# Splitting the q/k projections of the stick-breaking heads straight out of PSUM, on ScalarE and VectorE

### What is the reference?

```python
def _stick_breaking(q, k, v):
    scale = SB_HEAD_DIM ** -0.5
    def block(args):
        qb, t0 = args
        z = jnp.einsum('bqhd,bkhd->bhqk', qb, k).astype(jnp.float32) * scale
        q_idx = t0 + jnp.arange(Q_BLOCK)
        strict = key_idx[None, :] < q_idx[:, None]
        log_1mb = jnp.where(strict, jax.nn.log_sigmoid(-z), 0.0)
        between = lax.cumsum(log_1mb, axis=3, reverse=True) - log_1mb
        w = jnp.where(strict, jnp.exp(jax.nn.log_sigmoid(z) + between), 0.0)
        return jnp.einsum('bhqk,bkhd->bqhd', w.astype(v.dtype), v)
```

### Which lines change?

The weights' columns are exchanged, so that q comes out on partitions 0 to 63 of the bank and k on 64 to 127. The copy to `kq`, the cast and GpSimd's subtraction are gone. ScalarE writes the high parts of q (scaled) and of k in two activations over 64 partitions each, straight from PSUM to where the scores read them; VectorE writes the low parts in two operations over 64 partitions each, reading PSUM again. One transfer per tile is left, which doubles q's high part. Queries are now (high, high) in `sb_ma` and (zero, low) in `sb_mb`: the product of low and low is left out, and the scores are still two matmuls over 128 partitions. The lower half of `sb_mb` is set to zero once. The eight pieces of a projection now take 7 of 10 steps (the first takes two pieces), one step later than before; bank 7 is free again for the next projection when VectorE has read it.

```diff
-SB_PROJECT = ((0, 2, 0), (0, 3, 10), (1, 0, 20), (1, 1, 30), (1, 2, 40))
+SB_PROJECT = ((0, 2, 1), (0, 3, 11), (1, 0, 21), (1, 1, 31), (1, 2, 41))
 SB_AT = {i: [(ahead, n, i - first) for ahead, n, first in SB_PROJECT if first <= i <= first + 8] for i in range(50)}
-SB_RAW, SB_HI = DC - 1, DC
-SB_SPLIT = (11, 12, 13, 14, 15, 16, 19, 20)
+SB_PART = {0: (0, 1), 1: (2,), 2: (3,), 3: (4,), 4: (5,), 5: (6,), 6: (7,)}
+SB_HI, SB_LO = 7, 8
+SB_SPLIT = (12, 13, 14, 15, 16, 17, 21, 22)
...
-                sb_q = sb("sb_q", [P, 2, S], F32R, a)
-                sb_ma, sb_mb = sb_q[:, 0], sb_q[:, 1]
+                sb_ma = sb("sb_ma", [P, S], F32R, a)
+                sb_mb = sb("sb_mb", [P, S], F32R, a)
                 sp_hi = sb("sp_hi", [P, 4, TQ], F32R, a)
-                kq = sb("kq", [P, TQ], F32, a)
             with ExitStack() as a:
...
-            def spread(h, n):
-                cols = slice(n % NT * TQ, (n % NT + 1) * TQ)
-                landed, before = sp_dup[n % 2], n // 2 * 48
-                sp.wait_ge(sp_top, h * NT + (n + 1))
-                sp.dma_start(sb_s[HD:P, cols].bitcast(F32), sb_ma[0:HD, cols].bitcast(F32)).then_inc(landed, 16)
-                sp.wait_ge(sp_rest, h * NT + (n + 1))
-                sp.dma_start(sb_s[0:HD, cols].bitcast(F32), sb_mb[0:HD, cols].bitcast(F32)).then_inc(landed, 16)
-                sp.wait_ge(landed, h * 96 + (before + 32))
-                sp.dma_start(sb_q[0:HD, :, cols].bitcast(F32), sb_q[HD:P, :, cols].bitcast(F32)).then_inc(landed, 16)
+            def double_q(h, n):
+                cols = slice(n * TQ, (n + 1) * TQ)
+                sp.wait_ge(sp_act, h * 8 + (2 * n + 1))
+                sp.dma_start(sb_ma[HD:P, cols].bitcast(F32), sb_ma[0:HD, cols].bitcast(F32)).then_inc(sp_dup[n % 2], 16)
 
...
                     if t == NT - 1 and more:
                         sp.wait_ge(sb_o, h * N_ST + (1 + SB_STEPS.index((NT - 1, 4, 0))))
                         load_v(h + 1, 0, 4)
-                        spread(h, NT + 1)
+                        double_q(h + 1, 1)
                         sp.wait_ge(sb_o, h * N_ST + (1 + N_ST))
                         load_v(h + 1, 4, SB)
                     sp.wait_ge(sb_acc, 1 + h * N_ST + (SB_LAST[t] + 1))
                     sp.dma_start(y_rows[t][:, :, bass.ts(h, HD)], acc[:, t % 2]).then_inc(sb_yout[t % 2], 16)
-                    if t < 2 or t == 2 and more:
-                        spread(h, t + 2)
+                    if t < 2:
+                        double_q(h, t + 2)
+                    elif t == 2 and more:
+                        double_q(h + 1, 0)
 
             load_v(0, 0, 4)
             load_v(0, 4, SB)
             for n in range(2):
-                spread(0, n)
+                double_q(0, n)
...
             def sb_scores(h, i):
                 t, kb, j0 = SB_STEPS[i % N_ST]
                 if kb == 0:
-                    pe.wait_ge(sp_dup[t % 2], h * 96 + 48 * (i // N_ST * 2 + t // 2 + 1))
+                    n = i // N_ST * NT + t + 1
+                    pe.wait_ge(sp_act, h * 8 + 2 * n)
+                    pe.wait_ge(sp_dve, h * 8 + 2 * n)
+                    pe.wait_ge(sp_dup[t % 2], h * 32 + 16 * (i // N_ST * 2 + t // 2 + 1))
...
             def sb_slot(h, i, more):
                 for ahead, n, at in SB_AT[i]:
-                    if at < DC and (more or not ahead):
+                    if at in SB_PART and (more or not ahead):
                         if at == 0:
-                            pe.wait_ge(sp_raw, h * NT + (ahead * NT + n))
-                        project(h + (C_SB + ahead), n, 7, sp_ps, (at,))
+                            k = ahead * NT + n
+                            pe.wait_ge(sp_act, h * 8 + 2 * k)
+                            pe.wait_ge(sp_dve, h * 8 + 2 * k)
+                        project(h + (C_SB + ahead), n, 7, sp_ps, SB_PART[at])
...
             pe.wait_ge(mm_ka, 4)
+            pe.wait_ge(sb_zero, 1)
...
-            def sb_raw(h, n, bank=7):
-                if n:
-                    act.wait_ge(sp_rest, h * NT + n)
+            def sb_stack_hi(h, n, k, bank=7):
+
+                cols = slice(n % NT * TQ, (n % NT + 1) * TQ)
                 act.wait_ge(sp_ps, h * NT + (n + 1))
-                nc.scalar.activation(kq[:], ps[:, bank, :], ACT.Copy, scale=kq_scale).then_inc(sp_raw, 1)
+                dst, src, scale = ((sb_ma[0:HD, cols], ps[0:HD, bank, :], HD ** -0.5), (sb_s[HD:P, cols], ps[HD:P, bank, :], 1.0))[k]
+                nc.scalar.activation(dst, src, ACT.Copy, scale=scale).then_inc(sp_act, 1)
 
             def sb_slot(h, i, more):
                 if 1 <= i and (more or i <= N_ST):
                 if 3 <= i and (more or i < N_ST + 3):
                     sb_exp_w(h, i - 3)
                 for ahead, n, at in SB_AT[i]:
-                    if at == SB_RAW and (more or not ahead):
-                        sb_raw(h, ahead * NT + n)
+                    if at == SB_HI and (more or not ahead):
+                        for k in range(2):
+                            sb_stack_hi(h, ahead * NT + n, k)
...
             act.wait_ge(trig_out, 32)
             for q in range(2):
                 act.wait_ge(vg_out[q], 1 + 32 * 4 * (N_V + N_G))
-            act.wait_ge(const_ok, 7)
             for n in range(2):
-                sb_raw(0, n, LEAD_BANK[n])
+                for k in range(2):
+                    sb_stack_hi(0, n, k, LEAD_BANK[n])
             for i in range(SB_LEAD):
                 sb_slot(0, i, True)
...
-            def sb_top(h, n):
+            def sb_stack_lo(h, n, k, bank=7):
 
                 cols = slice(n % NT * TQ, (n % NT + 1) * TQ)
-                dve.wait_ge(sp_raw, h * NT + (n + 1))
-                nc.vector.tensor_copy(sb_ma[:, cols], kq[:]).then_inc(sp_top, 1)
+                dve.wait_ge(sp_act, h * 8 + (2 * n + 2))
+                if k == 0:
+                    nc.vector.scalar_tensor_tensor(out=sb_mb[HD:P, cols], in0=ps[0:HD, bank, :], scalar=HD ** -0.5,
+                                                   in1=sb_ma[0:HD, cols].bitcast(F32), op0=ALU.mult, op1=ALU.subtract).then_inc(sp_dve, 1)
+                if k == 1:
+                    nc.vector.tensor_tensor(sb_s[0:HD, cols], ps[HD:P, bank, :], sb_s[HD:P, cols].bitcast(F32),
+                                            ALU.subtract).then_inc(sp_dve, 1)
 
             def sb_slot(h, i, more):
                 for ahead, n, at in SB_AT[i]:
-                    if at == SB_HI and (more or not ahead):
-                        sb_top(h, ahead * NT + n)
+                    if at == SB_LO and (more or not ahead):
+                        for k in range(2):
+                            sb_stack_lo(h, ahead * NT + n, k)
                 if i >= 5:
                     sb_add(h, i - 5)
                 if 1 <= i and (more or i <= N_ST):
                         split_lo(h + (C_SB + 1), NARROW, dc)
 
             dve.wait_ge(trig_out, 32)
+            nc.vector.memset(sb_mb[0:HD, :].bitcast(F32), 0.0).then_inc(sb_zero, 1)
             for n in range(2):
-                sb_top(0, n)
+                for k in range(2):
+                    sb_stack_lo(0, n, k, LEAD_BANK[n])
             for i in range(SB_LEAD):
                 sb_slot(0, i, True)
...
-            def sb_rest(h, n):
-
-                cols = slice(n % NT * TQ, (n % NT + 1) * TQ)
-                pool.wait_ge(sp_top, h * NT + (n + 1))
-                pool.sem_inc(pool_go, 1)
-                nc.gpsimd.tensor_tensor(sb_mb[:, cols], kq[:], sb_ma[:, cols].bitcast(F32), ALU.subtract).then_inc(sp_rest, 1)
-
-            def stick(h, more):
+            with pool.Fori(0, SB_H) as h:
                 for i in range(N_ST):
-                    for ahead, n, at in SB_AT[i + 1]:
-                        if at == SB_HI and (more or not ahead):
-                            sb_rest(h, ahead * NT + n)
                     j0 = SB_STEPS[i % N_ST][2]
                     pool.wait_ge(sb_hi, h * N_ST + (i + 1))
                     pool.sem_inc(pool_go, 1)
                     nc.gpsimd.tensor_tensor(ring_r[:, i % 4, j0 * P:], ring[:, i % 4, j0 * P:],
                                             sp_hi[:, i % 4, j0 * P:].bitcast(F32), ALU.subtract).then_inc(sb_lo, 1)
-
-            for n in range(2):
-                sb_rest(0, n)
-            with pool.Fori(0, SB_H - 1) as h:
-                stick(h, True)
-            stick(SB_H - 1, False)
...
-    def head(first, second, h):
-        return np.concatenate([part[n][:, h * HD:(h + 1) * HD] for n in (first, second)], axis=1)
+    def head(q, k, h):
+        return np.concatenate([part[q][:, h * HD:(h + 1) * HD], part[k][:, h * HD:(h + 1) * HD]], axis=1)
 
     narrow = [kv[:, c * P:(c + 1) * P] for c in range(4)]
-    narrow += [head("sb_k", "sb_q", h) for h in range(SB_H)]
+    narrow += [head("sb_q", "sb_k", h) for h in range(SB_H)]
```

More of the change, by code:

```diff
@@ L232, in build @@
         gsub_b = small[:, 64:128]
-        kq_scale = small[:, 62:63]
         lam_in = small[:, 128:256]
```

(8 more changed lines are left out.)

### Where does the old version spend its time?

One profiled execution on the slowest core, in us unless ns is written; L12 is line 12 of the kernel. 1 busy time (PEld: TensorE's weight loads), 2 busy tenths in 40 slices (PEclk: granted clock), 3 DMA queues, 4 the chain that ended last, 5 costly groups with the idle time before them and its releaser, 6 DMA issues.

```text
span 1846.6 us, 34070 instructions
## 1 busy us (share of the span) xinstructions
PE 1774.1 (96%) x11424; PEld 1520.2 (82%) x11424; DVE 1233.3 (67%) x2608; ACT 1040.7 (56%) x2314; POOL 666.8 (36%) x627
## 2 busy tenths in 40 slices
PE   6999999899999999999999999999799999999998
PEld 5999999878888888888888887777577667778886
DVE  7712888757777787877787854344577777755553
ACT  6421112257667676767676743344599999962221
POOL 0000000045555555555555621112257666750000
PEclk9999999999999999999999999999699999999999
DMA  7433223221212121212212113323731432136532
GB/s 226 119 74 113 69 68 113 70 49 33 52 28 54 28 60 28 51 28 51 47 33 51 32 48 115 112 87 111 155 75 46 88 73 50 35 113 228 179 133 76
DMA packets 128049, 147.91 MB, mean 80 GB/s; under 512 B 83536, under 2 KB 92368, under 8 KB 126544
## 3 DMA queue, kind: packets, MB, share of 16 engines
q1 hardware_dynamic: 126304, 140.91, 27.6%
q0 software_dynamic: 1648, 5.77, 1.1%
HBM read 87.92 MB, written 41.94 MB: 70 GB/s over the span
## 4 chain that ended last, share of the span: by engine, by line
PE 75%; DVE 8%; ACT 8%; issue 4%; POOL 3%; DMA 1%; SPq 0%; ACTq 0%; POOLq 0%; DVEq 0%
PE ps L701 10%; PE ps L687 6%; PE ps L657 6%; PE ps L658 5%; PE ps L659 5%; PE ps L640 4%; PE ps L642 4%; PE ps L641 4%; PE ps L899 3%; PE ps L901 3%; PE ps L900 3%; ACT p L1181 3%; PE ps L675 3%; PE ps L676 3%; PE ps L868 3%
## 5 line engine op out<-in xcount | busy, mean ns | idle before, releaser
L1681 POOL TENSOR_TENSOR ring_r<-ring,sp_hi 128x512 fp32r<-128x512 f32 (+1 forms) x320 | 360.7, 1127 | 281.0 <-DVE sp_hi L1442 281.0
L701 PEld LDWEIGHTS ps<-v,ring 128*128 128x128 f32 x2176 | 285.7, 191 | 22.8 <-issue 4.1
L701 PE MATMUL ps<-v,ring 128*128 128x65 f32 x2176 | 279.9, 268 | 0.2 <-DVE acc L1459 0.2
L1070 ACT ACTIVATE ring<-ps 128x512 f32<-128x512 f32 (+1 forms) x320 | 171.3, 535 | 184.1 <-PE ps L676 106.7
L640 PE MATMUL ps<-w_hl,ht_hi 128*128 128x256 f32 x768 | 212.9, 277 | 0.7 <-DVE w_hl L1284 0.6
L641 PE MATMUL ps<-w_hl,ht_hi 128*128 128x256 f32 x768 | 212.6, 277 | 0.0
L642 PE MATMUL ps<-w_hl,ht_lo 128*128 128x256 f32 x768 | 212.6, 277 | 0.0
L657 PE MATMUL ps<-ht_hi,w_hl 128*128 128x512 f32 x448 | 203.2, 454 | 1.8 <-ACT kq L1088 0.9
L1727 POOL TENSOR_TENSOR p<-p 128x1024 f32<-128x1024 f32 (+4 forms) x96 | 165.4, 1735 | 105.1 <-ACT p L1190 105.0
L1553 DVE TENSOR_REDUCE small<-ps 128x1 f32<-128x1024 f32 (+4 forms) x192 | 168.9, 906 | 50.0 <-PE ps L829 50.0
L1439 DVE SCALAR_TENSOR_TENSOR ring<-ring,ps 128x512 f32<-128x512 f32 (+1 forms) x320 | 191.4, 598 | 11.6 <-ACT ring L1075 8.8
(11 more groups left out here) (201 smaller groups left out, 3768.7 us busy)
## 6 DMA issues: line engine op xcount, KB each, us to landing
xb<-in_x SPq DMA_DIRECT2D x16, 512.0 KB, 3.9
gate_scr<-ring SPq DMA_DIRECT2D x64, 128.0 KB, 1.8
sb_s<-sb_q SPq DMA_DIRECT2D x64, 128.0 KB, 2.2
sb_q<-sb_q SPq DMA_DIRECT2D x32, 256.0 KB, 3.0
cs<-rot_scr SPq DMA_DIRECT2D x32, 256.0 KB, 4.2
gb<-gate_scr SPq DMA_DIRECT2D x16, 512.0 KB, 3.6
yb<-y_scr SPq DMA_DIRECT2D x16, 512.0 KB, 4.4
xr<-in_x SPq DMA_DIRECT2D x16, 512.0 KB, 4.2
```

The source lines that it names most:

```text
L701: mm = pe.matmul(ps[:, 4 + i % 2, j * (HD + 1):(j + 1) * (HD + 1)], ring[:, 4 + i % 2, j * P:(j + 1) * P], v1[:, kb, :], start=True, stop= ...
L1681: nc.gpsimd.tensor_tensor(ring_r[:, i % 4, j0 * P:], ring[:, i % 4, j0 * P:], sp_hi[:, i % 4, j0 * P:].bitcast(F32), ALU.subtract).then_in ...
```

### What were the times without the change?

| | |
|---|---|
| median of three executions | 1848.36 us (1848.27 to 1848.78) |
| profiled execution | 1848.36 us, span 1846.6 us |
| busy share of the span, TensorE matmul | 96% |
| VectorE / ScalarE / GpSimd | 67% / 56% / 36% |
| steps of the stick-breaking heads, from the span's start | about 385 to 1080 us |
| chain that ended last: TensorE, VectorE, ScalarE, GpSimd | 75%, 8%, 8%, 3% |
| a full-width step on VectorE (timeline): multiply, subtract, maximum, cast | 0.42, 0.42, 0.68, 0.43 us |
| the same on ScalarE: exp, log, exp | 0.60, 0.62, 0.60 us |
| the same on GpSimd: low part | 1.30 us |
| the same on TensorE (chain of waits): scores, sums, values | 0.47, 0.47, 0.84 us |

### What was predicted before the run?

TensorE, issuing back to back in the eight stick-breaking heads, was taken to bound the kernel. Stalls of +16 us, -6 for GpSimd waits and -2 at the lead-in made +8 us, 1856 us, range 1841 to 1870.

### What happened to the run time?

Change in run time: +1.2%.

The kernel after takes 1873.86 us (median of four, 1870.4 to 1875.21) where the kernel before takes 1848.57 us beside it: a ratio of 1.0119, 95% interval 1.0105 to 1.0134, which is 22.0 us slower. The ratio is taken over all 24 executions of the kernel after (1866.64 to 1875.34 us, median 1871.14), which is why it gives less than the 25.3 us between the two medians. The profiled execution took 1872.79 us, with a span of 1871.0 us, 24.4 us more than before.

What follows compares the result with a forecast made beforehand.

Steps and rivals of the forecast that it cites:

- the main term: In the stick-breaking heads: value matmuls wait for the accumulation that frees their bank, near 0.5 us, 32 times, 16 us.
- TensorE issues back to back in the heads: In the eight stick-breaking heads: one loop step lasts 2.53 us, or about 1.77 us of TensorE without a projection piece.
- No matmul goes away: Whole kernel: matmuls stay; GpSimd loses 32 subtractions, SyncE two of three transfers per block, off the path except at waits.
- Two copies of 0.59 us and two subtractions of 0.69 us: In the heads: ScalarE's copies take 1.2 us instead of 0.68; VectorE's subtractions out of PSUM add 0.75 us.
- The accumulation ends 4.0 us after the sums: After the copies' step: 0.6 + 1.2 + 1.4 + 0.84 us, against TensorE's need at 3.55 us; a stall near 0.5 us.
- Half of GpSimd's 12.4 us comes back: Where TensorE waits for GpSimd: half of 12.4 us of waits is taken back, minus 6 us in the sum.
- The lead-in gives back 2 us: At the lead-in: a chain of three transfers becomes one, about 2 us less.
- The strongest rival: Engine slack swallows 1.3 us of later VectorE work; GpSimd and lead-in waits go: about 1840 us; faster by over 0.2%: 0.27.
- The second rival: In the heads: three steps in ten without projection let TensorE run ahead, whatever the work; no chance was given.

### Why was the prediction wrong in size?

The main cause, shown: the accumulation that frees the bank of the value matmuls stands in VectorE's program behind the two low parts, which themselves wait for ScalarE. With only that order changed, and all work kept, the kernel took 1.0022 of the time before instead of 1.0119, and the period of a head (from a copy out of PSUM in one head to the same copy in the next) fell from 90.22 to 88.39 us, where it was 88.00 before. That is 14.6 of the 17.8 us that the eight heads had lost.

The step that failed is the size of the main term, the stall of the value matmuls: it was put at 0.5 us a tile, 16 us in all, and measures some 0.7 us a tile, 23 us. The forecast also took back too much (6 us for GpSimd where some 4 came back, 2 us at the lead-in where nothing did) and had TensorE's clock at nothing.

Point by point.

- TensorE issues back to back in the heads, so each stall adds to the time: right. The period of a head grew by 2.22 us, and eight of them are 17.8 us of the 22.0.
- No matmul goes away, and the work taken from GpSimd and the transfers is off the path except where TensorE waits for it: right in the heads.
- Two copies of 0.59 us and two subtractions of 0.69 us: right; they measured 0.58 and 0.59, 0.69 and 0.69 us. Reading PSUM over 64 partitions costs what 128 cost. The Trainium skill ("VectorE: DVE Perf Modes", section "Why PSUM operands drop a tier") says that a VectorE operand in PSUM allows no more than the single rate for float32. The trace agrees: of two operations with one input and 256 columns, the copy out of PSUM takes 0.42 us and the cast out of SBUF 0.29 us.
- The accumulation ends 4.0 us after the sums, TensorE needs it after 3.55 us, a stall near 0.5 us, 32 times, 16 us: the mechanism was right and the size too small. From the start of the sums' second matmul to the start of the value matmuls it is 0.80 to 1.03 us in all 28 tiles of the seven periods measured, where 0.17 to 0.24 us are usual, so the stalls are 0.6 to 0.9 us each. Over the matmuls of one head these intervals grew by 2.58 us, 20.6 us for eight heads. The value matmuls behind a stall also take a little longer from start to start, 0.31 us a head, 2.5 us for eight. The two make 23.1 us. The stall of 0.9 us, one in four, is on the diagonal, where the steps are narrower than those that the forecast was worked out for: there the accumulation ends 4.1 us after the sums, near the 4.0 of the forecast, but TensorE would be ready after 3.4 us instead of 3.55.
- Half of GpSimd's 12.4 us comes back, minus 6: right in kind and too large. The 12.4 us were the idle time of the matmuls (3.2 us) and of their weight loads (9.2 us) added up, which overlap. From start to start, the first matmul of the sums follows the one ahead of it sooner by 0.52 us a head, 4.2 us for eight. With 23.1 us of stalls, 4.2 us given back and 1 us less in all other places, the heads come to 17.8 us. With the accumulation ahead of the low parts, 4.7 us came back at the sums, while the intervals ahead of the value matmuls had grown by only 8.2 us: what GpSimd gives back does not hang on the stalls.
- The lead-in gives back 2 us, as three transfers become one: wrong in sign. The wait for the transfer went, but the first pieces of the next projection now wait until VectorE has read the bank. The first of these matmuls in the timeline of the kernel after, with the idle time before it:

```profile
388.92 0.47 PE L654 MATMUL ps<-ht_hi,w_hl 128*128 128x512 f32 x1 [2.31 <-DVE sb_s L1473]
```

  From the first tile's copy to the third's it is 22.84 us, against 22.21 before.
- Not in the sum: TensorE's clock. In the profiled execution it fell in the last head, where no projections are left, in the stretch of the second of two stalls of 0.45 and 0.93 us. Busy time by engine in 2 us stretches (PE, PEld, DVE, ACT, POOL, then the granted clock, DMA share, GB/s):

```profile
1060.00:1062.00 2.00, 1.55 (x11) 1.15 (x10) 1.93 (x5) 2.00 (x5) 0.00 (x0) 1.00 0.00 0
1062.00:1064.00 2.00, 1.07 (x5) 0.68 (x5) 1.93 (x5) 0.71 (x2) 1.40 (x2) 0.79 0.00 0
1064.00:1066.00 2.00, 2.00 (x11) 1.91 (x9) 1.48 (x4) 1.21 (x3) 1.43 (x2) 0.50 0.00 0
...
1072.00:1074.00 2.00, 2.00 (x11) 1.81 (x10) 1.27 (x4) 0.41 (x1) 0.00 (x0) 0.65 0.03 8
1074.00:1076.00 2.00, 2.00 (x18) 1.92 (x18) 1.23 (x3) 1.78 (x5) 0.46 (x1) 1.00 0.00 0
```

  About 10 us ran at a clock of 0.50, the lower level of 1.2 GHz. From ScalarE's copy of the last tile to the end of the heads it took 47.9 us, against 43.7 before and 43.0 with the accumulation first, where the clock stayed at 1.00. Not all of the 4.2 us need be the clock: with the old schedule put back, the same stretch took 45.6 us at a clock of 1.00, by its stalls alone. Over the 24 executions of the kernel after the time goes with the mean granted clock: 1866.6 to 1870.4 us in the four at 0.985 or more, 1869.2 to 1875.3 us in the twenty below that. What makes the clock fall was not shown. The profiled execution with the old schedule put back had more and longer stalls and kept 1.00 there; three other executions of that kernel had a mean clock of 0.982 instead of 0.987 and took 3.5 us longer, so it is no clean case against stalls.
- The 3.9 us ahead of ScalarE's first copy of a tile are not explained by the change: 2.35 us of them are there before the first operation that it touches (the last matmul of the memory's keys and values starts at 372.09 against 369.74 us). The other 1.6 us go with the clock: the granted clock was 0.92, 0.50 and 0.73 in the three stretches of 2 us from 372 us, where the kernel before and the one with the accumulation first, whose first copy is not late, stayed at 1.00. With the low parts cut to 8 columns the first copy is as late and the clock fell as well (0.83, 0.50, 0.82). What makes the 2.35 us and this fall was not found.

So the forecast of +8 us was 16 - 6 - 2, where the heads alone measured 23 - 4 - 1, and the lead-in and the clock took more instead of giving back. The direction was forecast for the right reason; the errors of size all point the same way, and together they put the result outside the range.

The strongest rival ahead of the result was that slack between the engines swallows the later VectorE work, and the kernel gets faster, about 1840 us (by the forecast's own terms, 12.4 and 2 us less, it would be 1834). The kernel after shows no such slack. The rival nearly holds for another kernel: with the accumulation ahead of the low parts the same 1.38 us are swallowed, and 3.1 us over the heads are left, so even that one is not faster than before. For these 3.1 us the traces name ScalarE's last exponential, 5.2 us of waits in 15 places, behind the two copies; no run took the second copy alone away.

The second rival, that three steps in ten without a projection let TensorE run out of work, fell. In the kernel before, the new schedule alone costs 10.9 us, of which 9.9 us are waits for its chain of three transfers. In the kernel after, the old schedule put back makes it 40.9 us slower than before instead of 22.0.

### What carries over to other kernels?

When work is put into an engine's program that waits for another engine, look for what stands behind it: an operation that is ready and frees another engine's buffer goes ahead of it, and may fit the idle time at no cost. Price a new stall at the narrow steps too, not at the full-width one alone. Before an old wait is taken as a credit, see whether its row adds matmuls and weight loads, which overlap. A period taken between the same instruction in two iterations, and an interval from one matmul's start to the next, are surer than sums of waits where the ends of matmuls are modelled.

### What did the runs show of the hardware?

VectorE's cast between two SBUF tensors stretches while GpSimd computes. Two casts of 384 columns in the kernel before, the first beside a subtraction of GpSimd for all but its last 0.2 us, the second beside one for 0.2 us only:

```profile
388.39 1.28 POOL L1681 TENSOR_TENSOR ring_r<-ring,sp_hi 128x512 fp32r<-128x512 f32 x1 [3.54 <-DVE sp_hi L1442]
...
388.70 1.18 DVE L1442 CAST sp_hi<-ring 128x384 fp32r<-128x384 f32 x1
```

```profile
645.47 0.40 DVE L1442 CAST sp_hi<-ring 128x384 fp32r<-128x384 f32 x1
```

1.18 us against 0.40 us; the casts of this width that meet no subtraction take 0.36 us. The first one ends 0.2 us after GpSimd's subtraction does. The first low part of the kernel after, which reads PSUM, shows no such spread: 683 to 686 ns in all of its 32 executions, though some run beside a subtraction of GpSimd for 0.65 us.
